# A decoder layer on eight cores: the shift of the first convolution part as a bias, two value and gate tiles moved, k ahead of the second x block, and the last two tiles finished in PSUM

### Which function is being tuned?

```python
mod = silu(c) @ ada_w + ada_b
shift_m, scale_m, gate_m, shift_f, scale_f, gate_f = split(mod, 6)
h = x * (1.0 + scale_m) + shift_m
z = h @ w_in                       # columns: cg, xin, bg, q, k, v, g, 512 each
u = cg * xin
y_conv = bg * (conv_w[0]*up[:, 0:s] + conv_w[1]*up[:, 1:s+1] + conv_w[2]*up[:, 2:s+2])   # up: u padded by 2
q, k = rotary(q), rotary(k) * 128 ** -0.5
r = head_groupnorm(retention(q, k, v))      # chunks of 128 tokens, four heads
mix = concat([y_conv, silu(g) * r]) @ w_out
x = layernorm(ALPHA * x + gate_m * mix)
h = x * (1.0 + scale_f) + shift_f
ff = (silu(h @ w_gate) * (h @ w_up)) @ w_down
x = layernorm(ALPHA * x + gate_f * ff)
```

### What was edited?

It does six things. (1) The load of the first w_in part goes ahead of the two shift blocks of the modulation and is one load, and the first part (c1) of the first block is computed on x * (1 + scale), without the shift; the shift's share is 64 matmuls of one column each, with the shift split into two bfloat16 halves, and is added as a bias when ScalarE moves c1 out of PSUM. (2) The weights and the projection of k come ahead of the second x block and its first convolution group. (3) v and g of tiles 2 and 3 are computed in iterations 2 and 3 and not with tiles 0 and 1; the convolution fillers of the second block spread over iterations 1 to 4, the third x block is modulated in iteration 4, and the modulation blocks move to later iterations. (4) The head normalization of tiles 0 to 2 is done one iteration earlier on ScalarE. (5) The loads of the second gate row and of the third rope table are issued later. (6) Tile 14, like tile 15, is summed and centred out of PSUM; the 1/std of tile 15 is computed on GpSimd ahead of the last add of tile 14, and the last add of tile 13 ahead of the 1/std of tile 14.

```diff
@@ -69,18 +69,17 @@
     F[0][0] = conv(4)
-    c = conv(5)
-    F[1] = [[], [], [c[0]], [c[1]] + ada(0) + [c[2]]]
-    for n in (2, 3):
-        c = conv(4 + n)
-        F[n] = [[c[0]] + x(2, 4 * n - 8, 4 * n - 7), ada(n - 1) + x(2, 4 * n - 7, 4 * n - 5), [c[1]] + x(2, 4 * n - 5, 4 * n - 4), [c[2]]]
-    c = conv(8) + conv(9) + conv(10) + conv(11)
-    F[4] = [[c[0]], [], [c[1]] + ada(3), []]
-    F[5] = [[c[2]], [], [c[3]] + ada(4), [c[4]]]
-    F[6] = [[c[5]], [], [c[6]] + ada(5), []]
-    F[7] = [[c[7]], [], [c[8]] + ada(6), [c[9]]]
-    F[8] = [[c[10]] + x(3, 0, 2), x(3, 2, 4), [c[11]] + ada(7), [("c1", 12)]]
-    F[8][2] = [c[11]] + x(3, 4, 8) + ada(7)
+    c = conv(5) + conv(6) + conv(7)
+    F[1] = [[c[0]], [c[1]], [c[2]], ada(0)]
+    F[2] = [[c[3]], [], [c[4]], ada(1)]
+    F[3] = [[c[5]], [], [c[6]], []]
+    F[4] = [[c[7]] + x(2, 0, 2), x(2, 2, 4), ada(2) + x(2, 4, 8), [c[8]]]
+    for n in (5, 6, 7):
+        c = conv(3 + n)
+        F[n] = [[c[0]], [], [c[1]] + ada(n - 2), [c[2]]]
+    c = conv(11)
+    F[8] = [[c[0]] + x(3, 0, 2), ada(6) + x(3, 2, 4), [c[1]] + x(3, 4, 8) + ada(7), [c[2], ("c1", 12)]]
@@ -392,20 +394,31 @@
             e.wait_ge(s["act_sc"], 1)
-            for i in range(4):
+            for i in range(3):
                 e.wait_ge(d_ada[2 + i], 16)
                 mod_columns(adab[i], (4, 4, 5, 6)[i], (0, 4, 0, 0)[i])
-            for half in range(2):
-                e.wait_ge((d_win[0], s["d_win0b"])[half], 16)
-                e.wait_ge(s["act_h"], 2 * half + 2)
-                e.wait_ge(s["dve_h"], 2 * half + 2)
-                for cc in range(4):
-                    for kc in range(4 * half, 4 * half + 4):
-                        ins = e.matmul(ps[cc], lhsT=win[:, 0, kc, cc * 128:(cc + 1) * 128], rhs=hT[0][:, kc, :],
-                                       start=(kc == 0), stop=(kc == 7))
-                    if half == 1:
-                        ins.then_inc(s["pe_c1"], 1)
+            e.wait_ge(d_win[0], 16)
+            e.wait_ge(s["act_hu"], 4)
+            e.wait_ge(s["dve_hu"], 4)
+            for cc in range(4):
+                for kc in range(8):
+                    ins = e.matmul(ps[cc], lhsT=win[:, 0, kc, cc * 128:(cc + 1) * 128], rhs=hT[1][:, kc, :],
+                                   start=(kc == 0), stop=(kc == 7))
+                ins.then_inc(s["pe_c1"], 1)
+            e.wait_ge(d_ada[5], 16)
+            mod_columns(adab[3], 6, 0)
+            e.wait_ge(s["dve_sh"], 2)
+            for cc in range(4):
+                for kc in range(8):
+                    for part in range(2):
+                        ins = e.matmul(ps[7][:, cc:cc + 1], lhsT=win[:, 0, kc, cc * 128:(cc + 1) * 128], rhs=sh2[:, kc, part:part + 1],
+                                       start=(kc == 0 and part == 0), stop=(kc == 7 and part == 1))
+            ins.then_inc(s["pe_b1"], 1)
+            e.wait_ge(s["act_h"], 4)
+            e.wait_ge(s["dve_h"], 4)
+            e.wait_ge(s["dve_b1"], 1)
             e.wait_ge(d_win[1], 16)
             for cc in range(4):
                 proj_conv(1, cc, 4 + cc).then_inc(s["pe_c2"], 1)
@@ -451,13 +464,15 @@
                 if it == ("c1", 4):
-                    e.wait_ge(s["dve_yc"], 1)
+                    e.wait_ge(s["dve_rb"], 5)
                 if it == ("c2", 4):
                     e.wait_ge(s["dve_rb"], 1)
                 if it == ("c3", 4):
                     e.wait_ge(s["dve_rb"], 4)
-                if it in (("ada", 0), ("ada", 1), ("ada", 2)):
-                    e.wait_ge(s["act_sg"], it[1] + 2)
+                if it == ("ada", 0):
+                    e.wait_ge(s["dve_rb"], 8)
+                if it == ("ada", 1):
+                    e.wait_ge(s["act_sg"], 1)
@@ -549,58 +564,48 @@
-            def first_gate(lo, hi):
-                e.wait_ge(d_win[6], 16)
-                for t in range(lo, hi):
-                    e.wait_ge(s["dve_rb"], 4 + t + 1)
-                    proj_first(t, 3, t).then_inc(s["pe_vg"], 1)
-            for it in FILL[0][0]:
-                fill(it)
             e.wait_ge(d_win[4], 16)
             for t in range(4):
-                if t == 0:
-                    e.wait_ge(s["act_cs"], 5)
-                else:
-                    e.wait_ge(s["dve_yc"], t + 1)
+                e.wait_ge(s["dve_yc"], t + 1)
                 proj_first(t, 1, t).then_inc(s["pe_qk"], 1)
+            for it in FILL[0][0]:
+                fill(it)
             e.wait_ge(d_win[5], 16)
-            for t in range(4):
-                if t < 2:
-                    e.wait_ge(s["dve_rb"], t + 2)
-                if t == 2:
-                    e.wait_ge(s["dve_yc"], 5)
-                proj_first(t, 2, (5, 6, 7, 4)[t]).then_inc(s["pe_vg"], 1)
+            for t in range(2):
+                e.wait_ge(s["dve_rb"], t + 2)
+                proj_first(t, 2, 5 + t).then_inc(s["pe_vg"], 1)
...
                 transpose_qk(n - 1)
-                if n == 1:
-                    first_gate(0, 2)
                 for it in before_S:
                     fill(it)
                 scores(n - 1)
                 state(n - 1)
-                if n == 1:
-                    first_gate(2, 4)
                 for it in before_qk:
                     fill(it)
                 if n >= 4:
                     e.wait_ge(s["act_h"], 8 * (n // 4))
                     e.wait_ge(s["dve_rb"], 2 * n)
                     if n == 4:
-                        e.wait_ge(s["act_sg"], 4)
-                        e.wait_ge(s["dve_ada"], 3)
+                        e.wait_ge(s["act_sg"], 2)
+                        e.wait_ge(s["dve_ada"], 2)
                     proj_tok(n, 0, s["pe_qk"])
                 if n >= 2:
                     transpose_y(n - 2)
                 retention(n - 1)
-                if n == 1:
-                    e.wait_ge(s["act_v"], 4)
                 for it in before_vg:
                     fill(it)
-                if n >= 4:
+                if n == 1:
+                    e.wait_ge(d_win[6], 16)
+                    for t in range(2):
+                        e.wait_ge(s["dve_rb"], 4 + t + 1)
+                        proj_first(t, 3, t).then_inc(s["pe_vg"], 1)
+                if n >= 2:
                     e.wait_ge(s["act_sg"], n)
+                    if n == 2:
+                        e.wait_ge(s["dve_rb"], 8)
+                        e.wait_ge(s["dve_ada"], 1)
                     if n == NT - 1:
                         e.wait_ge(s["act_h2"], 4)
                     proj_tok(n, 2, s["pe_vg"])
@@ -705,12 +710,17 @@
+            e.wait_ge(s["dve_mod"], 1)
+            e.wait_ge(d_x[0], 16)
+            for dc in range(4):
+                e.activation(out=hT[1][:, dc, :], in_=xblk[:, dc, :], func=AF.Copy, scale=modT[:, 8 + dc:9 + dc]).then_inc(s["act_hu"], 1)
             for dc in (0, 1, 4, 5):
                 e.wait_ge(s["dve_mod"], 2 if dc < 4 else 3)
                 h_mod(0, dc)
+            e.wait_ge(s["dve_b1"], 1)
             for cc in range(4):
                 e.wait_ge(s["pe_c1"], cc + 1)
-                e.activation(out=Cs4[cc], in_=ps[cc], func=AF.Copy).then_inc(s["act_cs"], 1)
+                e.activation(out=Cs4[cc], in_=ps[cc], func=AF.Identity, bias=b1[:, cc:cc + 1], scale=one1[:, 0:1]).then_inc(s["act_cs"], 1)
@@ -765,21 +775,15 @@
-            for t in range(4):
+            for t in range(2):
                 e.wait_ge(s["pe_vg"], t + 1)
-                v_evac(t, (5, 6, 7, 4)[t])
+                v_evac(t, 5 + t)
...
                 qk_evac(n - 1)
-                if n in (2, 3, 4):
-                    norm_heads(n - 2)
                 if 13 <= n < 15:
                     x1_norm(2 * n - 26)
-                if n == 1:
-                    for t in range(4):
-                        e.wait_ge(s["pe_vg"], 4 + t + 1)
-                        e.activation(out=sg_t[t], in_=ps[t], func=AF.Silu).then_inc(s["act_sg"], 1)
@@ -793,8 +797,12 @@
                     fill(it)
-                if n >= 4:
-                    norm_heads(n - 1)
+                norm_heads(n - 1)
+                if n == 1:
+                    for t in range(2):
+                        e.wait_ge(s["pe_vg"], 3 + t)
+                        e.activation(out=sg_t[t], in_=ps[t], func=AF.Silu).then_inc(s["act_sg"], 1)
+                if n >= 2:
                     e.wait_ge(s["pe_vg"], 2 * n + 1)
                     v_evac(n, 2)
                     e.wait_ge(s["pe_vg"], 2 * n + 2)
@@ -836,7 +844,7 @@
             def x2_norm(n):
-                e.wait_ge(s["dve_lng2"], n + 1)
+                e.wait_ge(s["dve_lng2"], n + 1 if n < NT - 2 else NT)
                 e.wait_ge(s["pl_rstd2"], n + 1)
                 e.activation(out=xn3[n % 4], in_=xn3[n % 4], func=AF.Copy, scale=l2[n % 2]["rstd"][:, 0:1]).then_inc(s["act_x2"], 1)
@@ -869,6 +878,8 @@
             def h_mod(tb, dc):
                 e.wait_ge(d_x[0], 16 * (tb + 1))
+                if tb == 1 and dc == 4:
+                    e.wait_ge(s["pe_c1"], 4)
```

(123 more changed lines are left out.)

### What did one profiled run look like?

One profiled execution on the slowest core, in us unless ns is written; L12 is line 12 of the kernel. 1 busy time (PEld: TensorE's weight loads), 2 busy tenths in 40 slices (PEclk: granted clock), 3 DMA queues, 4 the chain that ended last, 5 costly groups with the idle time before them and its releaser, 6 DMA issues.

```text
span 830.3 us, 12685 instructions; the slowest of 8 cores (826.0 to 830.3 us)
## 1 busy us (share of the span) xinstructions
PE 767.1 (92%) x4232; PEld 380.1 (46%) x4232; DVE 438.6 (53%) x745; ACT 222.9 (27%) x392; POOL 275.3 (33%) x302
## 2 busy tenths in 40 slices
PE   0098989999999999999999999999999999999993
PEld 0033445544554555545544444444444444444661
DVE  0137354675787765475489833212124422278866
ACT  1111353436334465514431100111110011122321
POOL 2012244755655543111044300121210024344755
PEclk9999998999999999999999999999999999999997
DMA  8999989550202552355366500242421026434212
GB/s 149 197 177 217 175 243 197 122 137 5 76 21 77 137 119 77 82 120 124 57 144 154 134 1 0 77 99 54 99 55 25 1 77 151 78 77 127 93 74 113
DMA packets 19934, 85.96 MB, mean 104 GB/s; under 512 B 2464, under 2 KB 2720, under 8 KB 17056
## 3 DMA queue, kind: packets, MB, share of 16 engines
q0 software_dynamic: 8496, 43.52, 29.9%
q1 hardware_dynamic: 11376, 41.64, 14.7%
HBM read 116.08 MB, written 8.39 MB: 150 GB/s over the span
## 4 chain that ended last, share of the span: by engine, by line
PE 82%; DMA 9%; issue 3%; DVE 2%; POOL 2%; ACT 1%; DVEq 0%; POOLq 0%; ACTq 0%
PE ps L624 37%; PE ps L651 18%; PE ps L382 8%; PE ps L438 6%; PE ps L373 6%; DMA arena<-ada_w_l 6%; DMA arena<-x_l 4%; PE ps L390 2%; PE ps L445 2%; PE ps L507 1%; PE ps L481 1%; POOL arena L1238 1%; PE ps L547 0%; PE ps L549 0%; PE ps L533 0%
## 5 line engine op out<-in xcount | busy, mean ns | idle before, releaser
L624 PE MATMUL ps<-arena 128*128 128x512 bf16 (+1 forms) x1520 | 308.7, 363 | 0.0
L624 PEld LDWEIGHTS ps<-arena 128*128 128x128 bf16 x1520 | 148.6, 98 | 155.7 <-issue 1.7
L651 PE MATMUL ps<-arena 128*128 128x512 bf16 x704 | 154.6, 379 | 0.9 <-DVE arena L1066 0.9
L1066 DVE TENSOR_TENSOR arena<-ps,arena 128x512 bf16<-128x512 f32 (+1 forms) x95 | 61.8, 651 | 165.0 <-PE ps L624 149.8
L813 ACT ACTIVATE arena<-ps 128x512 f32<-128x512 f32 (+1 forms) x95 | 53.3, 564 | 308.3 <-PE ps L624 308.2
L651 PEld LDWEIGHTS ps<-arena 128*128 128x128 bf16 x704 | 68.8, 98 | 82.7 <-issue 1.2
L382 PE MATMUL ps<-arena 128*128 128x512 bf16 x384 | 86.8, 379 | 0.1
L373 PE MATMUL ps<-arena 128*128 128x512 bf16 x352 | 83.5, 386 | 3.2 <-ACT arena L705 2.3
L1328 POOL TENSOR_TENSOR arena<-arena 128x1024 bf16<-128x1024 f32 x22 | 52.5, 2388 | 102.1 <-PE ps L651 101.6
L1264 POOL DMA_DIRECT2D arena<-w_gu_l x37 | 21.6, 586 | 170.3 <-PE ps L624 165.0
L1112 DVE TENSOR_TENSOR arena<-ps,arena 128x512 f32<-128x512 f32 x62 | 42.2, 689 | 36.1 <-PE ps L651 35.9
(11 more groups left out here) (92 smaller groups left out, 737.4 us busy)
## 6 DMA issues: line engine op xcount, KB each, us to landing
arena<-w_gu_l POOLq DMA_DIRECT2D x37, 512.0 KB, 5.4
arena<-ada_w_l POOLq DMA_DIRECT2D x12, 1024.0 KB, 11.7
arena<-w_down SPq DMA_DIRECT2D x22, 512.0 KB, 3.7
arena<-x SPq DMA_DIRECT2D x16, 512.0 KB, 3.7
out<-arena SPq DMA_DIRECT2D x15, 512.0 KB, 2.7
arena<-w_in_l POOLq DMA_DIRECT2D x6, 1024.0 KB, 46.9
arena<-x_l POOLq DMA_DIRECT2D x2, 2048.0 KB, 26.2
arena<-x_l SPq DMA_DIRECT2D x2, 2048.0 KB, 17.0
```

The lines of the kernel that those rows point to most:

```text
L624: ins = e.matmul(ps[pb + gu][:, 0:ncol], lhsT=wgu[w][:, gu, kc, :], rhs=h2T[b][:, kc, cs], start=(kc == 0), stop=(kc == 7))
L651: ins = e.matmul(ps[pb + half], lhsT=aT[:, tb, fi, t * 128:(t + 1) * 128], rhs=wd_s[:, fi, half * 512:(half + 1) * 512], start=(fi == 0), ...
L1066: e.tensor_tensor(out=aT[:, b, fi, cs], in0=ps[2 * (k % 2) + 1][:, 0:ncol], in1=sgate[k % 4][:, 0:ncol], op=ALU.mult).then_inc(s["dve_a"], 1)
```

### How fast was the old version?

| what | value |
|---|---|
| time, median of 3 runs | 830.91 us (830.83 to 831.59) |
| profiled execution: its own time | 831.83 us |
| its span on the slowest core (826.0 to 830.3 over the eight) | 830.3 us |
| TensorE matmul busy (PE) | 767.1 us, 92% |
| VectorE / ScalarE / GpSimd busy | 438.6 / 222.9 / 275.3 us |
| mean rate of the DMA engines | 104 GB/s |
| first 60 us: DMA share in the stretches of 10 us | 0.79, 1.01, 1.00, 1.00, 1.05, 1.03 |
| granted TensorE clock, 120 to 140 us | 0.83 (100 to 120 us: 1.00) |
| TensorE busy in 820 to 831 us | 0.00 us |

### Did it help?

The kernel now needs 1.3% more time.

The changed kernel takes 1.0134 times the time of the kernel before (95% interval 1.0114 to 1.0154): 842.18 us (841.73 to 842.83 us in three runs) where the kernel before takes 831.07 us.

A forecast was written before the change was run, and what follows sets the result against it. Loads were to bound the kernel to about 70 us, then TensorE, then normalization of tiles 14 and 15. Start 0, iterations 1 to 4 5.4 us, end about 1.7 us: together about 7 us, 824.0 us, range 820.0 to 828.0.

The forecast's parts named there:

- After that TensorE is the bound up to the last tile: From about 70 us, where loads stop binding, TensorE was to set the time until normalization of tiles 14 and 15.
- 3 us for a modulation block: Iterations 1 to 4: allowance of 3 us new wait, the first modulation block being wanted earlier while the third x block loads.
- The early first part and the k reordering, counted together as 0: Start: bias delays the second part to near 53.5 us, k fills the 2.30 us wait for the second x block; 0.
- Iterations 1 to 4 give 5.4 us: Iterations 1 to 4: modulation wait 2.9, low clock 3.4 and normalization waits 2.1 us gone, less 3 us new wait.
- The wait of 2.88 us for a modulation block: Iterations 1 to 4: this wait was to go, modulation blocks being needed later than they land; counted as 2.9 us.
- The three waits for the head normalization, 2.1 us: Iterations 1 to 4: normalizing the heads an iteration earlier was to remove these three waits, 2.1 us.
- The new order at the end removes about 1.7 us: End: VectorE waits 1.86 us for tile 15's 1/std behind GpSimd's last adds; reordering was to remove about 1.7 us.
- The way to the other side: Start: narrow matmuls leave TensorE at low clock, early modulation block waits; about 832.5 us. Chance of slower 0.04.

### Why was the prediction wrong?

The prediction was 824.0 us, 7 us faster; the changed kernel takes 842.18 us, 1.0134 times the time before.

- **"After that TensorE is the bound up to the last tile": this step failed, and the wait that broke it was not in the sum at all.** The only new wait that the sum allowed was 3 us for a modulation block. The change moves the modulation of the third x block into iteration 4. The sync queue's program issues the load of the fourth x block when that modulation is done and, only behind it, the second 512 KB of the output weights (w_out). So these were issued at about 140.2 us, right behind a 2 MB load, and landed 18.68 us later; GpSimd, whose order is fixed, waited 15.12 us for them ahead of the retention's work, and TensorE waited 9.97 us for q and k and came back at the low clock (granted 0.51 from 160 to 170 us). Moving that one load ahead of the x load brings the time back to 831.33 us, 1.0009 times the kernel before; holding the x load back in the kernel before, with nothing else of the change, costs 1.0113. The prediction looked at when weights are used and not at what stands ahead of them in the queue that issues them.

  It is the place right behind the large load that made the small one slow. In the kernel before it was issued no earlier (140.37 us on the same core), but the x load had landed by then, and it took 9.2 us; issued ahead of the x load it took 3.3 to 3.6 us. In the changed kernel its buffer had been free for 7.4 us in which the queue issued nothing (DMA share 0.01 from 130 to 140 us). That delay alone would have cost little: issued at 140.23 us and landing in 3.6 us, the rows would have been there at 143.8 us, and GpSimd asked for them at 144.0 us (an estimate from these numbers; no run tried it). In the kernel before with the x load held back, the load was issued about 0.5 us after its buffer was free and still took 13.6 to 22.0 us. The page "DMA: Bandwidth & Descriptors" of the Trainium skill, section "Queues, rings and completion order", says that the descriptors of one issuing engine are taken up in the order of its rings on each DMA engine, and that an engine takes turns between the rings of different issuers. The trace agrees as far as it goes: the small load landed 18.68 us after its issue, with the x load ahead of it in its own queue and a modulation block asked for at 143.37 us by GpSimd's.

- **"The early first part and the k reordering, counted together as 0": right up to the first q/k transposes, mis-sized behind them.** That the early part gains nothing, and that the bias (the shift's share, added when the first part is moved out of PSUM) delays the second part, held: it began at 52.95 us, where an estimate of 53.5 us was given. With the w_out load moved ahead of the x load in the changed kernel, TensorE began the first transposes at 90.8 us, 3.4 us ahead of the kernel before (94.2 us), and 16 matmuls of v (3.5 us) had been put off: the two cancel there, as counted. But the new start is not free. With the start of the kernel before put back as well, and k still early, the kernel takes 828.43 us, against 831.33 us with the bias: 2.9 us. Of these 0.9 us are there at the first transposes; the two parts behind the narrow matmuls took 16.38 us where 64 matmuls take 14.0 us at the full clock. At the fifth group of transposes it is 2.2 us, and in between, from 100 to 120 us, the granted clock was 0.91 on six of the eight cores with the bias and 1.00 on all eight without it; why is open. The possibility had been named as the way to the slower side; alone it would have made the change no gain, not a loss.

- **"Iterations 1 to 4 give 5.4 us": mis-sized.** The wait of 2.88 us for a modulation block is gone, and the 3 us of new wait allowed for the first such block did not come. The three waits for the head normalization, 2.1 us, are gone too; but the normalization now stands ahead of ScalarE's copy of the transposed q and k, and TensorE waits 1.8 us for that copy, where it waited 0.4 us before. And 1.9 us of new waits, for VectorE's mask, came in iterations 2 and 3, where the change leaves no matmul work between the scores and the step that needs their mask. Another 1.4 us are waited in iteration 9, behind convolution groups that moved. On six of eight cores, with the w_out load moved, the low clock moved to 100 to 120 us (0.91) rather than going away. A gain at this point was also partly borrowed: in that run TensorE began the fifth group of transposes at 140.9 us, 4.8 us ahead of the kernel before (145.7 us), but two convolution groups (16 matmuls, 3.5 us) and a modulation block (0.9 us) had been put off to later iterations, so that only 0.4 us were won (all means over the eight cores). With the old start the lead there is 7.0 us, 2.6 us after the same deduction, and that is about the 2.4 us by which that kernel beats the one before (828.43 against 830.82 us in the same series).

- **"The new order at the end removes about 1.7 us": 0 us.** The wait of VectorE for GpSimd did go, and its last step ends 6.6 us after the last matmul and not 8.6 us. But the add of tile 14 moved behind the 1/std of tile 15 on GpSimd and now ends 7.1 us after the last matmul, and the store of tile 15 is issued after that of tile 14. From the last matmul to the end are 12.1 us as before. The step asked when tile 15's 1/std comes, and not what then ends last. On GpSimd the adds of tiles 12 and 13 (4.65 us for the two) stand ahead of the 1/std of tile 14, which began at 829.59 us, where its statistics were ready at 827.44 us; so the add of tile 14 is late too.

- **The way to the other side** that the prediction gave, 832.5 us, combined the low clock after the narrow matmuls with a late modulation block. The first happened, the second did not, and the loss of 11 us came from elsewhere.

The clock's part in the main loss is read from the trace: after the 9.97 us without a matmul, 8 matmuls of 512 columns took 3.21 us where 8 had taken 1.89 us, and the granted clock of 160 to 170 us is 0.51, next to the lower of the two levels (1.2 of 2.4 GHz). The page "TensorE: Matmul & The Clock Gate" of the Trainium skill, section "HAM oscillation — how this bites in real kernels", says that a matmul stream which stops long enough for data comes back at the lower clock, so that the wait costs more than its length. The trace agrees, with these numbers.

### What carries over to other kernels?

Before moving work that releases a buffer, follow that release into the program of the queue that waits for it, and read what else stands behind that wait: a load that nothing in the change touches can be the one that becomes late. A stretch with an idle DMA share (here 0.01) just ahead of a wait for a transfer says that the load was issued late; whether that costs anything shows only beside the time that the load takes alone (here 3.3 to 3.6 us) and the time that it took (18.68 us, right behind a large load). When work is moved to later iterations, compare the position of the critical engine only after deducting what was put off.

### What did the runs show that was not expected?

- The same 512 KB load landed 3.3 to 3.6 us after its issue when it stood ahead of the 2 MB load of its queue, and 15.8 to 18.7 us after it when it stood right behind it (changed kernel, eight cores each); in the kernel before with the x load held back it took 13.6 to 22.0 us.
- Whether a wait reached TensorE had a sharp edge: in the kernel before with the x load held back, cores where GpSimd waited at most 6.8 us ended at 828.4 to 829.4 us, cores where it waited 12.8 us or more at 835.1 to 838.5 us.
- One and the same program, with the bias and with the w_out load moved ahead of the x load, gave the parts behind the narrow matmuls different clocks on different cores: 64 matmuls took 13.97 us on core 5 and 16.54 us on core 3 (granted clock in 40 to 60 us: 1.00 and 0.83). Why was not tried.
